# Transposing attention probabilities as two halves of 64 queries, on the two row halves of the array

## What was changed

Banded and difference pairs (the dense ones stay as they were) transpose every tile in two instructions: queries 0 to 63 lie on the upper 64 rows of the array and go to bank 0 of `tps`, queries 64 to 127 lie on the lower 64 rows and go to bank 1. Each loads 64 x 128 weights and streams 64 columns of the identity. The metas now go to the same two banks, behind the tiles. ScalarE's two copies read both banks and put the halves together, in segments of 64 queries, so that `probsT` and `metaT` hold the same values; `probsT` is laid out without gaps between the heads in banded pairs.

```diff
+            @property
+            def by_halves(self):
+                return self.differ or not self.wide
...
+        probsT_f = probsT_1.rearrange("p s o k q -> p s (o k) q")
+
+        def half_places(p):
+            return [64 * n for n in range((1 if p.differ else 2) * (len(p.tiles[0]) + 1))]
...
                     p.b = open_("o_")
+                    if p.by_halves:
+                        S, heads = probs_1[:, s % RING], (1,) if p.differ else (0, 1)
+                        columns = [S[:, o, c:c + P] for o in heads for c in p.tiles[o]] + [
+                            S[:, o, p.meta:p.meta + N_META] for o in heads]
+                        for x, to in zip(columns, half_places(p)):
+                            for r in range(2):
+                                rows = slice(64 * r, 64 * r + 64)
+                                ins = nc.tensor.transpose(tps[r][0:x.shape[1], to:to + 64], x[rows, :], ident[rows, rows])
+                        ins.then_inc(sems["p_full"], T.up("p_full"))
+                        return
...
                     def weights(o, k):
-                        return probsT_1[:, s % 2, o, k, :] if k < last else metaT[:, s % 2, 0 if p.joint else o, :]
+                        if k == last:
+                            return metaT[:, s % 2, 0 if p.joint else o, :]
+                        return probsT_1[:, s % 2, o, k, :] if p.wide else probsT_f[:, s % 2, o * last + k, :]
...
                     b = others(T, "o_")
+                    if p.by_halves:
+                        n, first_tile = (1, 4) if p.differ else (2, 0)
+                        at = 64 * n * k
+                        fn(metaT[0:N_META, s % 2, 2 - n:2].rearrange("p o (r q) -> p r o q", r=2),
+                           both[0:N_META, :, at:at + n * 64].rearrange("p r (o q) -> p r o q", o=n), ACT.Copy).then_inc(
+                            sems["metas"], T.up("metas"))
+                        fn(probsT_f[:, s % 2, first_tile:first_tile + n * k, :].rearrange("p n (r q) -> p r n q", r=2),
+                           both[:, :, 0:at].rearrange("p r (n q) -> p r n q", q=64), ACT.Copy).then_inc(
+                            sems["p_stored"], T.up("p_stored"))
+                        return
```

## The computation

```python
def _diff_attention(q, k, v, lam, table, pos):          # 4 heads, head size 64, values 128 wide
    def block(qb, start):                               # 128 queries at a time
        s = jnp.einsum('bqhcd,bshcd->bhcqs', qb, k).astype(jnp.float32) * scale + bias[None, :, None]
        p = jax.nn.softmax(s, axis=-1)
        attn = p[:, :, 0] - lam * p[:, :, 1]
        return jnp.einsum('bhqs,bshv->bqhv', attn.astype(v.dtype), v)
    ...
def _window_gqa(q, k, v, sinks, table):                 # 16 heads, 2 heads of keys and values
    def block(qb, start):
        ...                                             # keys: 16 metas and a window of 3 x 128
        s = jnp.einsum('bqkgd,bskd->bkgqs', qb, kc).astype(jnp.float32) * scale + bias[None]
        s = jnp.where(visible, s, NEG_INF)
        p = jax.nn.softmax(jnp.concatenate([s, sink_col], axis=-1), axis=-1)[..., :-1]
        return jnp.einsum('bkgqs,bskd->bqkgd', p.astype(vc.dtype), vc)
```

## Baseline

| | |
|---|---|
| median of three runs | 2178.78 us |
| span of the profiled execution | 2178.0 us |
| TensorE matmul (PE) busy | 2152.0 us, 99% |
| TensorE weight load (PEld) busy | 1826.1 us, 84% |
| VectorE (DVE) busy | 1094.7 us, 50% |
| ScalarE (ACT) busy | 817.1 us, 38% |
| 741 to 840 us, banded attention: PE / DVE / ACT busy | 96.4 / 68.9 / 69.2 us of 99 |
| 141 to 192 us, difference pairs: PE / DVE / ACT busy | 49.7 / 44.0 / 40.5 us of 51 |
| granted TensorE clock in both stretches | 1.00 |

### Profiler output for the unedited kernel

How to read it: one execution, slowest core, us unless ns; L and a number is a source line. 1 busy time by engine, 2 the same in 40 slices (tenths; PEclk the granted TensorE clock), 3 DMA queues, 4 the chain that set the end, 5 groups by cost and what they waited for, 6 DMA issues and landing times.

```text
span 2178.0 us, 32989 instructions
## 1 busy us (share of the span) xinstructions
PE 2152.0 (99%) x13003; PEld 1826.1 (84%) x13003; DVE 1094.7 (50%) x1677; ACT 817.1 (38%) x1358; POOL 877.4 (40%) x396
## 2 busy tenths in 40 slices
PE   8999999999999999999999999999999999999998
PEld 7987899999999767788888778888878788888886
DVE  5577655623633375430243379555664554443225
ACT  4248544213333374431243323243423432322224
POOL 2323534433443454444444433333434344444442
PEclk9999999999999999999999999999999999999999
DMA  5720145333433602333333375233223243332331
GB/s 161 173 57 2 37 129 157 88 88 117 127 96 91 188 2 59 88 96 97 88 95 97 87 166 168 64 92 87 79 80 94 78 117 95 96 94 84 96 102 61
DMA packets 375111, 210.69 MB, mean 97 GB/s; under 512 B 26464, under 2 KB 367553, under 8 KB 374097
## 3 DMA queue, kind: packets, MB, share of 16 engines
q1 hardware_dynamic: 364726, 192.60, 31.2%
q10 hardware_dynamic: 10266, 16.41, 2.8%
HBM read 196.96 MB, written 15.40 MB: 98 GB/s over the span
## 4 chain that ended last, share of the span: by engine, by line
issue 42%; PE 35%; POOL 19%; DVE 2%; ACT 1%; POOLq 0%; DVEq 0%; ACTq 0%
POOL w_lo L894 19%; PE acc L1032 8%; PE acc L1033 8%; PE acc L1034 8%; PE ops L1168 2%; PE acc L1120 2%; PE tps L1146 2%; PE ops L1162 1%; PE ops L1144 1%; PE acc L960 1%; PE tps L1092 0%; PE acc L962 0%; PE acc L961 0%; DVE probs L2416 0%; DVE a_n L2568 0%
## 5 line engine op out<-in xcount | busy, mean ns | idle before, releaser
L894 POOL TENSOR_TENSOR w_lo<-raw,w_hi 128x1024 fp32r<-128x1024 f32 x326 | 793.5, 2434 | 1165.7 <-ACT w_hi L1624 1155.9
L1624 ACT ACTIVATE w_hi<-raw 128x1024 fp32r<-128x1024 f32 x325 | 344.4, 1060 | 1028.8 <-PE acc L1034 1004.7
L1032 PE MATMUL acc<-hr_hi,w_hi 128*128 128x512 f32 x1056 | 421.8, 399 | 0.6 <-DVE qkv L3030 0.6
L1034 PE MATMUL acc<-hr_hi,w_lo 128*128 128x512 f32 x1056 | 417.8, 396 | 0.0
L1033 PE MATMUL acc<-hr_lo,w_hi 128*128 128x512 f32 x1056 | 417.6, 395 | 0.0
L1032 PE MATMUL acc<-hn_hi,w_hi 128*128 128x264 f32 (+1 forms) x872 | 256.9, 295 | 2.7 <-DVE hn_lo L2500 1.5
L1033 PE MATMUL acc<-hn_lo,w_hi 128*128 128x264 f32 (+1 forms) x872 | 253.4, 291 | 0.0
L1034 PE MATMUL acc<-hn_hi,w_lo 128*128 128x264 f32 (+1 forms) x872 | 253.2, 290 | 0.0
L1032 PEld LDWEIGHTS acc<-hr_hi,w_hi 128*128 128x128 f32 x1056 | 198.4, 188 | 49.4 <-issue 1.8
L1034 PEld LDWEIGHTS acc<-hr_hi,w_lo 128*128 128x128 f32 x1056 | 198.4, 188 | 48.0
L1033 PEld LDWEIGHTS acc<-hr_lo,w_hi 128*128 128x128 f32 x1056 | 198.5, 188 | 47.4 <-issue 0.7
(11 more groups left out here) (467 smaller groups left out, 3788.3 us busy)
## 6 DMA issues: line engine op xcount, KB each, us to landing
raw<-in_w_up SPq DMA_DIRECT2D x64, 512.0 KB, 4.0
raw<-in_w_down SPq DMA_DIRECT2D x64, 512.0 KB, 3.7
raw<-in_w_in SPq DMA_DIRECT2D x56, 512.0 KB, 3.8
raw<-in_w_ffn_gate SPq DMA_DIRECT2D x22, 512.0 KB, 3.8
raw<-in_w_ffn_up SPq DMA_DIRECT2D x22, 512.0 KB, 3.8
raw<-in_w_in_even SPq DMA_DIRECT2D x18, 512.0 KB, 8.6
raw<-in_w_ffn_down SPq DMA_DIRECT2D x16, 512.0 KB, 3.7
raw<-in_w_in_odd SPq DMA_DIRECT2D x10, 512.0 KB, 5.6
```

The lines of the kernel that those rows point to most:

```text
L894: nc.gpsimd.tensor_tensor(w_lo[:, part], raw[:, slot], w_hi[:, part].bitcast(F32), ALU.subtract).then_inc(sems["lo"], T.up("lo"))
L1032: mm(out, w_hi[:, part, w0 + k, :], xh, start=s0, stop=False)
L1034: ins = mm(out, w_lo[:, part, w0 + k, :], xh, start=False, stop=s1)
L1624: fn(w_hi[:, n % 2], raw[:, n % 4], ACT.Copy).then_inc(sems["hi"], T.up("hi"))
```

## Forecast, written ahead of the run

TensorE's order of turn, values and scores sets the pace, VectorE close behind. Of 15.5 us leaving TensorE, 8 us in banded and 3 in difference pairs shorten the kernel: 11 us, rounded down by one, gives 2169 us, range 2164 to 2180.

## Timing with the edit

About level: a run takes 0.31% less time than it did.

The changed kernel takes 2173.72 us, the median of 12 runs (2168.83 to 2180.97); the kernel before takes 2181.41 us in 12 runs beside it (2178.05 to 2186.55). The ratio is 0.9969, 95% interval 0.9955 to 0.9984: 0.3% faster, about 7 us. Both kernels scatter by 8 to 12 us.

What follows compares the result with a forecast made beforehand.

Steps and rivals of the forecast that it cites:

- The price of a half: Transpositions of banded and difference pairs: a pair of halves takes 0.06 us on TensorE instead of 0.11 for a whole one.
- The reason given: Halves alternate between row halves as score products already do, four of 401 columns taking 0.95 us.
- The rival: Transpositions: loading 64 x 128 weights limits halves, 0.144 us a pair, 10.5 us more, 2189 us; chance of slower 0.12.
- The sum for banded attention: 32 banded pairs: VectorE's chain holds two of four turns back, leaving 1.0 of 1.4 us per four pairs, 8 us.
- ScalarE's copies: Evictions on ScalarE after the transpositions keep their sizes and stay hidden.
- The term for the difference pairs: 17 difference pairs: 0.19 us won in each, 3 us, as the copy before the turn frees the bank late.
- each pair's VectorE idle time (0.24 us): Difference pairs: VectorE waits 0.24 us for the scores, and little more than that can be won.

## Review

### Why the prediction was right in its time and wrong in some of its terms

**The main cause: banded attention gave 7.2 us.** Transposing in halves in the 32 banded pairs alone, with all else as before, gave the whole gain (2173.40 us, ratio 0.9955, interval 0.9942 to 0.9967). In the trace four banded pairs fell from 10.61 to 9.68 us and the stage with its drain from 95.5 to 88.3. Forecast for it were 8 us, and 2169 us for the kernel; 2173.72 lies within 2164 to 2180. The forecast started from a median of three runs of 2178.78; in twelve runs the kernel before had 2181.41, and against that the change won 7.7 us by medians, 6.8 by the ratio, where 10 had been forecast. So of the 4.7 us between 2169 and 2173.72, 2.6 are the starting point and the rest is gain that did not come.

**The price of a half was right.** Forecast was 0.06 us for two halves instead of 0.11 for a whole transposition; measured 0.064. The reason given, that the row halves work side by side as in the score products, was right too: with the same halves issued upper ones first, then lower ones, a half took 0.050 us instead of 0.032, four pairs 10.30 us instead of 9.68, and the kernel 2178.48 us (ratio 0.9993, interval 0.9980 to 1.0006). The page TensorEngine Tiling (Array Packing) of the Trainium skill, section Key Properties, says that different tiles can load weights and multiply in parallel; the trace agrees, 0.064 us for a pair of alternating halves against 0.100 for two in a row. The rival, that 64 x 128 weight loads cost 0.072 us each and make the kernel slower (2189 us), fell: that row was of ordinary products, each of whose loads lasts 0.188 us (median) in the trace, while the loads for transpositions by halves last 0.137 us and passed at 0.032 us each.

**The sum for banded attention came near, in part by luck.** The forecast gave the turns of four pairs 1.4 us less, took a wait of 0.15 us for VectorE in one turn of four, concluded that two turns of four are held back, and left 1.0 us. Measured was 0.93 us, but by other terms. The turns gave 1.16 us (0.34 for a turn of sixteen halves, 0.24 for one of twelve), as a pair of halves takes 0.064 us and the gap from the last transposition to the first value product grew from 0.09 to 0.12 us. VectorE took nothing of this away, though before the change each banded turn starts 0.15 us after VectorE's last step on the output bank, whether the row names a wait or not. That loop contains TensorE's turn and values, so a shorter turn shortens it in full.

**ScalarE's copies did not stay hidden, as forecast, in one turn of four.** That turn (at 759.77) starts 0.37 us after VectorE's step instead of 0.15, and 0.22 us of the 1.16 are lost there. The profile names a scaling by GpSimd for it, but the program asks there for an older one. It also asks for ScalarE's copy of the turn before, which ended 0.26 us earlier, at 759.51. At 754.70, where the profile names that copy as the releaser, the distance is 0.26 us too, and so it is in all eight turns of the stage that are held back like this. So the trace puts the loss down to ScalarE's copy; no run made that copy shorter or earlier to confirm it.

**The loop with VectorE is one that the changed kernel need not have.** Before, a turn wrote the metas to the output bank and had to wait until VectorE had emptied it. With the change it writes to `tps` alone, but the program still opens the output bank ahead of the turn (`p.b = open_("o_")` in the diff), although only the values of the next round write to it. Opened there instead, the bank would be asked for one round later, and the turn would wait for its probabilities and ScalarE's copy. No run tried this, so what it would give is open.

**The term for the difference pairs failed.** Forecast were 3 us, 0.19 for each of 17 pairs; measured 0.5 us (51.3 to 50.8), and with halves in these pairs alone the kernel stayed at 2180.35 us (ratio 1.0, interval 0.9985 to 1.0015). The wrong step counted 0.05 us for each of five transpositions and nothing for what comes next. Ten halves do pass in 0.33 us, but the turn takes 0.45 to its first value product (0.54 before), and the ten full-width value products behind it 1.31 us instead of 1.21: 1.76 us in all against 1.75. Before, turn and values both used the full array; now the mode changes between them, and the first weight load of the values no longer starts 0.10 us ahead of its product. With the halves not alternating the values took 1.31 us as well, so it does not come from the alternation. With the value products on column halves of 64, whose weights are half as wide, the values took 1.25 us and the stage 50.3. The same page of the Trainium skill, same section, says that a change of tiling mode drains the engine; the trace agrees with 0.12 us between the halves and the first value product beyond the halves' own pace. That the change of mode is the cause is argued from these gaps: no run had row halves without one. In banded pairs the values used column halves already, so a change of mode stood there before and after, and only 0.03 us more went there (0.12 against 0.09).

**And one loop was read one pair too short.** The forecast took each pair's VectorE idle time (0.24 us) as what can be won per pair. The difference pairs run in a loop of two: VectorE from the first maximum to the next turn, 2.82 us, then TensorE from turn to end of scores, 2.92, and 0.14 between: 5.88 us, the pace of two pairs before and after. What TensorE saves counts once in two pairs. By that estimate the stage could have gained at most (0.55-0.33) x 17 / 2 = 1.9 us, had the values cost nothing more.

**What no step of the forecast had: a copy that is late in some executions.** Near 1280 us the first rotated keys wait for a DMA that swaps rows, and it shares the DMA engines with eight gathers of 64-element pieces. In the profile of the changed kernel that copy took up to 11.2 us, TensorE idled 5.57 us, ran at half the clock until after 1290 us, and the lead of 8 us was gone: hence equal spans of 2178.0 and 2177.9 us. It is a matter of the execution and not of the change: with halves in the banded pairs alone the profile had no such wait and a span of 2169.4 us, with the whole change and the value products on column halves the wait was 0.8 us and the span 2170.7, and with the gathers replaced by whole rows the changed kernel ran within 2168.66 to 2171.91 us, 8.0 us below the kernel before with the same loads. Only one of the six profiles with gathers shows the long wait. Why the copy is late in one execution and not in another was not found, nor whether it makes the slow executions of the kernel before, as its one profile has no such wait.

### What to carry to other kernels

Splitting a 128 x 128 float32 transposition into two alternating row halves saves about 40% of its time on TensorE (0.064 us against 0.11), but look at what runs before and after it: where the next products use the full array, they and the gap before them took nearly all of it back, and where they were on column halves already only 0.03 us of a turn went. A turn that keeps a fixed 0.15 us to another engine's instruction is probably waiting for it, even if the row names no wait; compare the distance in a row that does name it. Then ask whether your own saving lies inside that loop, over how many rounds it closes, and whether the new code still needs the wait at all. When one profile shows no gain, compare stage by stage and look at the scatter of the runs before believing it.

### What the runs showed of the hardware that was not expected

- Value products with 128 x 128 float32 weights right behind row-half transpositions take 0.10 us more for ten (1.31 against 1.21 us), with alternating halves and with halves in a row; the first weight load then starts with its product and not 0.10 us ahead.
- Halves of one row half in a row still pass at 0.050 us each, slightly less than half of a whole transposition's 0.11.
- After 5.57 us of idle time TensorE's granted clock was 0.50; four transpositions then took 1.12 us instead of 0.61, and eight score products 3.19 us instead of 1.68.
- The same small copy varies from one execution to another: with gathers of 64-element pieces in flight the longest took 6.9 to 8.3 us in five profiles and 11.2 us in a sixth; beside the same bytes in whole rows it took 6.3 and 5.2 us.
